# A residual block on eight cores: who halves the first columns, how many channel tiles the second input takes at a time, and where x tiles, query weights and row loads stand in their queues

## What was changed

VectorE, not ScalarE, makes the high parts of the first two columns' tiles (k = 0 and 1). In the second input TensorE takes three channel tiles per chunk, not two, and so the third no longer runs by itself around `spread_rstd`. The last two chunks of QUERY are halved ahead of x(1) on ScalarE and VectorE. `load_rows(6)` and `load_rows(7)` stand earlier among the gate loads, and `measure(5)`, `measure(6)` and `measure(7)` earlier among the halvings.

```diff
+    def wait_own_high(engine, k):
+        if k < 2:
+            engine.wait_ge(first_hi_ready, k + 1)
+        else:
+            engine.wait_ge(own_hi_ready, k - 1)
...
         load_rows(5)
         load_x(3)
-        load_stream(GATE0, (1, 2, 3))
-        load_stream(GATE1)
+        load_stream(GATE0, (1,))
         load_rows(6)
+        load_stream(GATE0, (2, 3))
+        load_stream(GATE1, (0,))
+        load_rows(7)
+        load_stream(GATE1, (1, 2, 3))
         spill_gates(0)
         load_stream(GATE2)
-        load_rows(7)
         spill_gates(1)
...
         def square_own(j):
+            for k in (2 * j, 2 * j + 1):
+                act.wait_ge(own_loaded[k], 16)
...
         for j in range(CHUNKS):
             for half in range(2):
-                split_own(2 * j + half)
+                if j >= 1:
+                    split_own(2 * j + half)
                 split_half(j, half)
...
         split_keys(0)
+        split_w(QUERY, (2, 3))
         split_x(1)
         measure(2)
         act.wait_ge(own_rstd_ready, 2)
-        split_w(QUERY, (2, 3))
...
         split_keys(1)
+        measure(5)
         split_w(GATE0, (1,))
         split_x(3)
-        measure(5)
         split_w(GATE0, (2,))
         for i in range(OWN):
             project_out(("za", i), i, attn_gate[:, i, :], ACT.Silu)
+        measure(6)
         split_w(GATE0, (3,))
         split_w(GATE1, (0, 1))
         gates_out(0)
-        split_w(GATE1, (2, 3))
-        measure(6)
+        split_w(GATE1, (2,))
+        measure(7)
+        split_w(GATE1, (3,))
         split_w(GATE2, (0, 1))
         gates_out(1)
         split_w(GATE2, (2, 3))
-        measure(7)
...
         def split_own(k):
-            dve.wait_ge(own_hi_ready, k + 1)
+            if k < 2:
+                dve.wait_ge(own_loaded[k], 16)
+                nc.vector.tensor_scalar(own_hi[:, k, :], own_raw[:, k, :], norm_g[:, k:k + 1], None, ALU.mult)\
+                    .then_inc(first_hi_ready, 1)
+            wait_own_high(dve, k)
...
         split_keys(0)
+        split_w(QUERY, (2, 3))
         split_x(1)
-        split_w(QUERY, (2, 3))
         conv_taps(2, 6)
...
             if j == CHUNKS - 1:
                 sum_squares()
-            for c in range(2):
+            for c in range(CT - 1):
                 second_input(c, outs[c], (2 * j, 2 * j + 1))
-        second_input(2, outs[2], range(KD // 2))
         spread_rstd()
-        second_input(2, outs[2], range(KD // 2, KD))
         second_input(3, claim(("b", 3))[:, 0:OWN_T], range(KD))
```

More of the change, by code:

```diff
@@ L421, in program @@
     own_loaded = [sem(f"own_loaded{k}") for k in range(KD)]
-    own_hi_ready, own_lo_ready = sem("own_hi_ready"), sem("own_lo_ready")
+    first_hi_ready, own_hi_ready, own_lo_ready = sem("first_hi_ready"), sem("own_hi_ready"), sem("own_lo_ready")
     squared_ready, summed_step = sem("squared_ready"), sem("summed_step")
@@ L1740, in _ @@
                 if part == 0:
-                    pe.wait_ge(own_hi_ready, k + 1)
+                    wait_own_high(pe, k)
                     pe.wait_ge((half_hi_ready, w_hi_ready)[k % 2], j + 1)
```

## The computation

```python
def reference(x, w_in, ...):                      # x (1, 2048, 1024) float32
    h = rmsnorm(x, norm_pre_g)
    u_c, z_c, q, k, v, z_a, g = split_cols(h @ w_in)
    a, b = split(u_c, 2)                          # first and second input, 512 channels each
    y_c = (silu(layernorm(causal_conv31(a * sigmoid(b)))) * silu(z_c)) @ w_conv_proj
    # 4 heads, two softmax maps each, ALiBi, mask by chunks of 64
    o = rmsnorm(softmax(q1 k1) v - lam * softmax(q2 k2) v, sub_g) * (1 - lambda_init)
    y_a = (o * silu(z_a)) @ w_attn_proj
    gates = sigmoid(g.reshape(..., 2, 1024))
    out = (gates[0] * y_c + gates[1] * y_a) @ w_out
    return x + rmsnorm(out, norm_post_g)
```

## Baseline

| | |
|---|---|
| time, median of 3 | 410.1 us (409.82 to 410.27) |
| the profiled execution's own time | 411.52 us |
| its span, slowest core (all cores) | 409.7 us (405.6 to 409.7) |
| TensorE busy | 397.5 us, 97% |
| VectorE busy | 280.4 us, 68% |
| ScalarE busy | 197.1 us, 48% |
| TensorE busy from 0 to 9 us | 6.68 of 9 us |
| from 20 to 30 us | 9.48 of 10 us |
| from 40 to 70 us (VectorE 28.21) | 29.04 of 30 us |
| from 70 to 130 us (VectorE 57.22) | 59.43 of 60 us |
| from 130 to 300 us | 170.00 of 170 us |
| from 300 to 350 us | 49.02 of 50 us |
| DMA, mean | 151 GB/s |

### Profiler output for the unedited kernel

The page is one execution under the profiler, slowest core; times in us unless marked ns, Lnnn a source line. Parts: engine busy times, 40 slices in busy tenths (PEclk is TensorE's granted clock), DMA queues, the critical chain, the costliest instruction groups (busy, mean ns, idle before and its releaser), DMA issues.

```text
span 409.7 us, 5517 instructions; the slowest of 8 cores (405.6 to 409.7 us)
## 1 busy us (share of the span) xinstructions
PE 397.5 (97%) x2075; PEld 338.7 (83%) x2075; DVE 280.4 (68%) x466; ACT 197.1 (48%) x298; POOL 57.8 (14%) x93
## 2 busy tenths in 40 slices
PE   7999999999999999999999999999999999999994
PEld 7989988888887888888888888888888878798783
DVE  1866999999979879636423163258548999989342
ACT  3756978718465363256044251122124786865120
POOL 0002204362013000300021020100000121323000
PEclk9999999999999999999999999999999999999999
DMA  7999764835786576100384411120120531665011
GB/s 182 311 342 329 259 222 160 269 124 174 223 304 237 205 260 229 52 2 0 92 297 176 129 53 51 53 61 16 53 77 26 187 97 49 234 188 204 22 53 52
DMA packets 23987, 61.98 MB, mean 151 GB/s; under 512 B 3084, under 2 KB 8472, under 8 KB 23832
## 3 DMA queue, kind: packets, MB, share of 16 engines
q1 hardware_dynamic: 22808, 60.32, 44.3%
q10 hardware_dynamic: 1152, 1.30, 1.4%
HBM read 55.31 MB, written 4.20 MB: 145 GB/s over the span
## 4 chain that ended last, share of the span: by engine, by line
PE 65%; DVE 15%; ACT 7%; DMA 6%; issue 4%; SPq 1%; POOL 0%; DVEq 0%; POOLq 0%; ACTq 0%
PE banks L1721 42%; PE banks L1833 16%; DMA b_raw<-w_early 4%; PE banks L1803 3%; ACT scores L1000 3%; PE banks L1940 2%; DVE w_lo L1156 2%; DVE kv_lo L1190 2%; PE banks L1960 2%; DMA w_raw<-w_early 2%; DVE conv_out L1237 2%; SPq L531 1%; DVE late_lo L1156 1%; DVE scores L1333 1%; ACT probs_t L1010 1%
## 5 line engine op out<-in xcount | busy, mean ns | idle before, releaser
L1721 PE MATMUL banks<-kv_hi,x_parts 128*128 128x512 f32 x320 | 98.7, 389 | 0.0
L1721 PEld LDWEIGHTS banks<-kv_hi,x_parts 128*128 128x128 f32 x320 | 59.9, 188 | 12.3
L1721 PE MATMUL banks<-kv_lo,x_parts 128*128 128x512 f32 x160 | 62.3, 389 | 0.0
L1833 PE MATMUL banks<-x_parts,kv_hi 128*128 128x512 f32 x192 | 59.5, 391 | 0.0
L1156 DVE TENSOR_TENSOR w_lo<-w_raw,w_hi 128x1024 fp32r<-128x1024 f32 x36 | 43.2, 1218 | 9.2 <-ACT w_hi L767 6.9
L1237 DVE SCALAR_TENSOR_TENSOR conv_out<-conv_in,small_all,conv_out 128x256 f32<-128x256 f32 x120 | 49.0, 476 | 0.0
L767 ACT CAST w_hi<-w_raw 128x1024 fp32r<-128x1024 f32 x32 | 33.0, 1046 | 19.1 <-DMA w_raw<-w_early 19.0
L1833 PEld LDWEIGHTS banks<-x_parts,kv_hi 128*128 128x128 f32 x192 | 35.7, 188 | 7.5
L1833 PE MATMUL banks<-x_parts,kv_lo 128*128 128x512 f32 x96 | 37.4, 389 | 0.0
L1721 PEld LDWEIGHTS banks<-kv_lo,x_parts 128*128 128x128 f32 x160 | 30.0, 188 | 6.3
L1000 ACT ACTIVATE scores<-scores,neg_max 128x1024 f32<-128x1024 f32 (+1 forms) x16 | 25.2, 1577 | 16.6 <-DVE neg_max L1342 16.6
(11 more groups left out here) (181 smaller groups left out, 759.8 us busy)
## 6 DMA issues: line engine op xcount, KB each, us to landing
w_raw<-w_early SPq DMA_DIRECT2D x32, 512.0 KB, 6.3
x_raw<-x_cols SPq DMA_DIRECT2D x16, 512.0 KB, 4.1
late_raw<-w_late SPq DMA_DIRECT2D x12, 512.0 KB, 4.2
kv_raw<-w_early SPq DMA_DIRECT2D x8, 512.0 KB, 13.7
rows_early<-x_rows SPq DMA_DIRECT2D x8, 512.0 KB, 5.9
rows_late<-x_rows SPq DMA_DIRECT2D x8, 512.0 KB, 5.1
w_raw<-w_early SPq DMA_DIRECT2D x8, 256.0 KB, 9.3
b_raw<-w_early SPq DMA_DIRECT2D x4, 512.0 KB, 16.3
```

Source lines behind the costliest of these rows:

```text
L1721: done = nc.tensor.matmul(out, a, w, start=first and part == 0, stop=last and part == 2)
L1833: done = nc.tensor.matmul(out.rearrange("p (a b n) -> p a b n", a=2, b=2), w[:, k, cols], x, start=k == 0 and part == 0, stop=k == KD - 1 ...
```

## A guess before measuring

TensorE, busy 97% of the span, was taken to bound the kernel. From 410.1 us, 1.1 (query weights) and 0.5 (rows) came off to 408.5 us; with a little back in new waits, 408.7 us, range 407.6 to 409.8.

## Measured

New time over old: 1.0031, so close to no change.

The kernel became slower: 411.68 us (median of 7 runs, 410.96 to 412.34) against 410.27 us (409.82 to 411.24), a ratio of 1.0031 with a 95% interval of 1.0018 to 1.0044. The forecast was 408.7 us. Every median in this document leaves out the runs in which the cores of one die showed a lower granted clock and the time was longer for it, and each ratio is worked out from the same runs.

A forecast was written before the change was run, and what follows sets the result against it.

The forecast's parts named there:

- chain from rstd_cols onward hardly moves: VectorE, TensorE's next real limit: its chain hardly moves, so 1.4 us mostly turns into more waiting for the query weights.
- other side: SyncE's queue holds gate weights behind ssq_ready, rstd_cols comes about 0.5 us later, swap's gain eaten: 411.0 us; slower 0.06.
- The waits for b_lo: Second input: a third channel tile per chunk hides TensorE's waits of about 0.3 us per chunk, some 0.9 us.
- The query weights: QUERY: halving the weights before x(1) brings w_lo about 1.15 us forward; 1.1 us reaches the end.
- The rows: Behind weight loads landing beside a row load: row loads moved ahead should remove TensorE's 0.5 us wait for w_lo.
- The start: TensorE's first product: with VectorE making own_hi instead of ScalarE, it could come up to 0.5 us earlier.

## Afterwards

### Why the prediction was wrong

**The outcome and its main cause.** The time went up by 1.4 us, from 410.27 to 411.68 us, where 1.6 us less was summed up. The main cause is the order of the second input. With three channel tiles per chunk, the two norm steps among its matmuls, sum_squares and spread_rstd, stand behind 54 and 72 of its matmuls, not 36 and 60. The row of norms, rstd_cols, is ready 1.85 us later after the second input's start (12.32 for 10.47 us), VectorE starts its chain that much later, and TensorE, which meets that chain at the start of QUERY and waits for it again in the middle of QUERY, comes 1.87 us later to token tile 1 where nothing else is changed (53.00 us after the second input's start, for 51.13 us). This part alone, on the kernel before, made 412.04 us of 410.17 us; the changed kernel with this part undone took 409.15 us. With three channel tiles kept and only the two norm steps back at 36 and 60 matmuls, token tile 1 came as early as with the part undone (50.02 us after the second input's start, for 51.87 us), so it is the place of the norm steps that costs and not the three tiles.

**That VectorE's "chain from rstd_cols onward hardly moves" was the step that failed.** The prediction saw that VectorE was TensorE's next real limit, and then put the delay of its chain at nothing, on the slowest core's timeline alone; the reason that it gave, that spread_rstd now stands behind a whole chunk, is one for its coming later. On that core TensorE had stood before b_lo, so the copy rstd_cols came 11.75 us after the second input's start, and with 12.32 us after it is only 0.57 us later. That is the 0.5 us which the prediction set aside as its other side. But six of the eight cores had no such waits to save (15.5 to 15.6 us for the stage, against 16.79 us on core 2 and 16.48 us on core 4), and to them the 12 matmuls more ahead of spread_rstd and the 18 more ahead of sum_squares came whole: 12.32 for 10.47 us.

**A wait was missed.** The fourth channel tile of the second input (tile 3) goes into the bank from which ScalarE copies rstd_cols, and nothing was left to run in between: TensorE's stage takes 16.38 us for 15.51 us. The Trainium skill, "Perfetto Trace Analysis", section "Matmuls", says that independent matmul groups should go round through different banks, so that emptying one overlaps the next group's matmuls; the trace agrees, with twelve matmuls between the copy's source and the bank's next use before, and a wait with 0.51 us of idle time where there are none. But this wait does not reach the end. With spread_rstd moved so that the bank wait was absent (15.48 us) and rstd_cols still 0.86 us later than with both norm steps back at their old places, token tile 1 came 0.86 us later all the same. What counts is the later start of VectorE's chain.

**The waits for b_lo: right in kind, worthless.** The third tile was to hide about 0.9 us in which TensorE waits for b_lo, the low part of the second input's weights. The profiled executions bear that out: of 24 cores with two tiles per chunk three lost 0.3 to 1.3 us in the stage to such waits, of 40 with three tiles none lost more than 0.1 us. But the stage itself is 0.87 us longer with the new order, so where the waits had been it fell only from 16.79 and 16.48 us to 16.38 us, and the way to token tile 1, with the gain in QUERY in it, from 52.45 and 52.12 us to 51.87 us. On the six other cores that way rose from 51.13 to 51.87 us. And in the execution with only the query weights swapped, the second input in its old order, no core lost time to them, so there needn't have been anything to save.

**The query weights: right by themselves.** Halving QUERY's last two chunks ahead of x(1) was forecast to bring 1.1 us; with this swap alone the kernel took 408.98 us for 410.17 us, and QUERY 11.70 us for 12.84 us. In the changed kernel the later chain ate it: 1.87 us later less 1.13 us for the swap is the 0.74 us by which token tile 1 is later.

**The rows: the sign was wrong.** The row loads and measures moved ahead were to remove a wait of 0.5 us. With them back where they were the changed kernel took 410.63 us, 0.46 us above the kernel before in place of 1.41 us, so they cost 0.95 us by the medians (0.8 us by the ratios). On a core whose data landed late, SyncE's list stood 5.0 us at row load 7 until a row tile had been measured, three weight loads then went out within 3 us, a gate's output waited on ScalarE behind a late cast, and the loads behind its spill went out at 111.15 us, 2.6 us later than before, with TensorE only 0.6 us later. On two of the four cores whose data landed late TensorE took 69.1 to 69.4 us for the stretch from token tile 1 to 2, with a wait of 1.1 us for w_lo in the gates on each, where the worst core before took 67.9 us; the early cores lost nothing (66.96 us).

**The other side was the nearer account.** As what could go wrong the prediction named SyncE's queue holding gate weights behind a row load, a later rstd_cols and a swap whose gain is eaten: 411.0 us. All three came, and it gave a slower kernel 0.06. Its rstd_cols was late by 0.5 us, where the runs showed 1.85 us.

**The start: right in kind, its worth open.** With own_hi made by VectorE the first product came 0.60 us after own_hi began, for 1.21 us. The second input nevertheless started at 21.82 us in the mean of the eight cores, for 21.95 us, which is no gain beside a scatter of more than 2 us between cores. The four cores whose data lands late, the slow ones of each profiled execution, do show one. In their mean the second input started at 22.3 to 22.6 us in the five kernels in which VectorE makes own_hi, and at 22.7 to 22.8 us in the three others. No run changed this alone, so whether those 0.3 us reach the end is not shown.

**The sum as measured.** Second input +1.8, swap -1.2, rows +0.8 to +0.95, and -0.3 of which the last section tells: +1.1 to +1.25 us, against +1.41 us by the medians and +1.3 us by the ratio. Each of the first three is known to about half a microsecond, so this agreement doesn't rule out a further term of some tenths, such as the start.

### What to carry to other kernels

Before a step such as a norm is moved among matmuls, count the matmuls ahead of it before and after and follow whoever waits for it, not only the waits that the move removes: here waits of about 1 us on two cores were removed, and the engine that set the pace on all eight was delayed by 1.85 us on the other six. Read an undisturbed core beside the slowest one, since the slowest core's waits can be its own. And a load that waits for an event of its own, in an in-order queue ahead of loads that wait for others, makes them all wait for it: measure what stands behind it.

### What the runs showed that had not been expected

Late in the attention, VectorE has a short idle time for which nothing but issue is named, in each kernel where VectorE does not make own_hi. Core 5 before:

```profile
329.98 0.16 DVE L1347 RECIPROCAL coef<-row_sum 128x1 f32<-128x1 f32 x1 [0.61 <-ACT scores L1000]
330.42 0.17 DVE L1342 TENSOR_SCALAR neg_max<-row_max 128x2 f32<-128x2 f32 x1 [0.27 <-issue]
```

It is there with the second input alone or the query swap alone too, as is the time that goes with it: the stretch from matmul 1595 to 1731 of TensorE's 2075 takes 19.6 us on every core of these three kernels. In the five in which VectorE's list has two instructions more it takes 19.3 us on 32 of the 40 cores and 19.4 to 19.8 us on the others. Nothing of the diff acts there. That the two instructions shift the place of the later ones in VectorE's stream, and so the idle time, was only argued; no run moved them by themselves. So some 0.3 us of the changed kernel's time is a gain that its diff doesn't explain.

The runs also scatter more in some of the kernels with the moved rows: the kernel before kept to 409.6 to 411.6 us and the swap alone to 408.5 to 409.1 us in the runs compared, but the kernel with the norm steps early ranged from 408.3 to 412.3 us. The changed kernel itself kept to 411.0 to 412.3 us in its seven runs, so that the moved rows widen the scatter is likely and not shown.
